# Down weights of an expert as two requests of 1 MB, each issued and waited for by halves

**Profile.** How to read it: one execution, slowest core, us unless ns; L and a number is a source line. 1 busy time by engine, 2 the same in 40 slices (tenths; PEclk the granted TensorE clock), 3 DMA queues, 4 the chain that set the end, 5 groups by cost and what they waited for, 6 DMA issues and landing times.

```text
span 1429.0 us, 29665 instructions
## 1 busy us (share of the span) xinstructions
PE 1092.0 (76%) x12801; PEld 641.5 (45%) x12801; DVE 475.9 (33%) x1238; ACT 253.1 (18%) x667; POOL 117.8 (8%) x172
## 2 busy tenths in 40 slices
PE   6999998789666676666667899998666767667574
PEld 4577898455323233233334566655232333333242
DVE  3635565553212212112122443434212212122123
ACT  3223332211101101010112241111111010111112
POOL 3000396100000000000001010100000000000000
PEclk9999999898988878888887898999878888788788
DMA  9532500698999999999999155379999999999994
GB/s 334 164 103 71 122 4 4 212 422 346 427 427 432 427 429 428 427 432 427 428 427 337 45 155 170 117 321 422 428 425 429 429 427 431 427 428 430 426 428 207
DMA packets 70221, 463.53 MB, mean 324 GB/s; under 512 B 12050, under 2 KB 32796, under 8 KB 45116
## 3 DMA queue, kind: packets, MB, share of 16 engines
q1 hardware_dynamic: 68492, 456.01, 78.3%
q0 software_dynamic: 1648, 6.33, 1.6%
HBM read 455.73 MB, written 6.59 MB: 324 GB/s over the span
## 4 chain that ended last, share of the span: by engine, by line
PE 47%; DMA 44%; DVE 5%; issue 2%; ACT 1%; SPq 1%; POOLq 0%; DVEq 0%; POOL 0%; ACTq 0%
DMA slot<-in_exp_w_up 42%; PE bank L775 11%; PE bank L1282 6%; PE bank L1274 5%; PE bank L1076 5%; PE bank L1289 4%; PE bank L1139 3%; DMA slot<-in_exp_w_down 2%; PE bank L980 2%; PE bank L971 1%; PE bank L745 1%; PE bank L825 1%; PE bank L997 1%; PE bank L945 1%; SPq L376 1%
## 5 line engine op out<-in xcount | busy, mean ns | idle before, releaser
L1282 PE MATMUL bank<-slot,arena 128*32 128x256 f32 x3968 | 305.8, 434 | 217.9 <-DMA slot<-in_exp_w_up 217.2
L1282 PEld LDWEIGHTS bank<-slot,arena 128*32 128x32 f32 x3968 | 131.3, 123 | 369.0 <-issue 177.4
L1476 ACT COPY arena<-bank 32x256 f32<-32x256 f32 x252 | 91.6, 364 | 633.4 <-PE bank L1289 631.2
L1274 PE MATMUL bank<-h,arena 128*32 128x256 f32 x1536 | 140.7, 518 | 20.1 <-DVE arena L1833 20.1
L1837 DVE STREAM_TRANSPOSE arena<-bank 128x256 f32<-128x256 f32 x64 | 28.9, 451 | 337.2 <-PE bank L1274 337.2
L1289 PE MATMUL bank<-slot,arena 128*32 128x256 f32 x1984 | 121.4, 386 | 5.8 <-DMA slot<-in_exp_w_down 5.8
L1274 PEld LDWEIGHTS bank<-h,arena 128*32 128x32 f32 x1536 | 66.9, 150 | 87.4 <-issue 49.9
L1337 PE MATMUL bank<-arena 128*128 128x512 f32 x128 | 70.9, 640 | 32.8 <-ACT arena L1476 22.7
L590 POOL TENSOR_SCALAR arena<-arena 128x1 f32<-128x1 f32 (+2 forms) x18 | 4.6, 255 | 1027.5 <-ACT h L1453 988.5
L1289 PEld LDWEIGHTS bank<-slot,arena 128*32 128x32 f32 x1984 | 65.6, 113 | 52.2 <-issue 11.1
L2234 DVE TENSOR_TENSOR x<-bank,x 128x512 f32<-128x512 f32 x64 | 44.1, 691 | 125.2 <-PE bank L1337 124.9
(11 more groups left out here) (399 smaller groups left out, 1249.4 us busy)
## 6 DMA issues: line engine op xcount, KB each, us to landing
slot<-in_exp_w_up SPq DMA_DIRECT2D x124, 2048.0 KB, 21.4
slot<-in_exp_w_down SPq DMA_DIRECT2D x62, 2048.0 KB, 17.0
slot<-in_w_in SPq DMA_DIRECT2D x6, 1536.0 KB, 7.2
slot<-in_w_out SPq DMA_DIRECT2D x4, 2048.0 KB, 7.9
arena<-in_exp_w_up SPq DMA_DIRECT2D x4, 2048.0 KB, 25.9
slot<-in_w_in SPq DMA_DIRECT2D x3, 2048.0 KB, 10.4
slot<-in_w_in SPq DMA_DIRECT2D x5, 1024.0 KB, 7.9
slot<-in_w_mem_kv SPq DMA_DIRECT2D x2, 2048.0 KB, 13.9
```

The lines of the kernel that those rows point to most:

```text
L1274: last = pe.matmul(ps[0][strip * CAP:(strip + 1) * CAP, 0:DW], G[:, t, :], h[:, t, strip * DW:(strip + 1) * DW], start=(t == 0), stop=(t = ...
L1282: last = pe.matmul(ps[bank][strip * CAP:(strip + 1) * CAP, 0:2 * FW], xs[par][:, k, :], up_cols(wup[slot_j], k, strip), start=(k == 0), st ...
L1476: last = act.copy(Y4[CAP * j:CAP * (j + 1), DW * u:DW * (u + 1)], ps[6 + j % 2][CAP * u:CAP * (u + 1), 0:DW])
```

**Starting point.**

- three runs: 1434.06 us median (1431.86 to 1434.8)
- profiled execution, its own time: 1430.63 us
- span of the profile: 1429.0 us
- TensorE matmul busy: 1092.0 us, 76%
- chain that ended last: PE 47%, DMA 44%; `slot<-in_exp_w_up` alone 42%
- idle of the up products (L1282) on up weights: 217.2 us
- idle of the down products (L1289) on down weights: 5.8 us
- down requests into the slots: 62 of 2048 KB, 17.0 us to landing (median)
- up requests into the slots: 124 of 2048 KB, 21.4 us to landing (median)

**Computes.**

```python
    def run_block(args):
        xb, e = args
        gu = xb @ w_up[e]                     # w_up[e]: 1024 x 1024
        return (jax.nn.silu(gu[:, :EXPERT_FF]) * gu[:, EXPERT_FF:]) @ w_down[e]   # w_down[e]: 512 x 1024
...
    contrib = rows.reshape(n_blocks * MOE_BLOCK, D)[dest] * flat_gate[order][:, None].astype(h.dtype)
    y = jnp.zeros((N, D), h.dtype).at[flat_tok[order]].add(contrib)
```

**Patch.** The down weights of a slot are requested as two halves of 1 MB, for two down products each, with a semaphore each. SyncE requests the first half when two of the four down products that read the old one are done, and the second after the other two. TensorE waits for a half only ahead of the two products that read it. In each partition a request now reads 8 KB in a row where it read 16 KB. The third expert's down weights were two requests before and keep their one wait.

```diff
+        def load_down_half(sp, e, sl, l, u, sem):
+            fs = slice(u * FF // 256, (u + 1) * FF // 256)
+            to = wdn[sl][:, fs, :] if sl < THIRD else wdn_third[u]
+            sp.dma_start(to, A["exp_w_down"][l, bass.ds(e, 1)].rearrange("e (p k) n -> p (e k) n", p=128)[:, fs, :]).then_inc(sem, 16)
+
+        def load_down(sp, e, sl, l, sems):
+            for u, sem in enumerate(sems):
+                load_down_half(sp, e, sl, l, u, sem)
...
-                load_down(sp, 1, 1, l, s["wdn1"])
+                load_down(sp, 1, 1, l, (s["wdna1"], s["wdnb1"]))
...
-                load_down(sp, 0, 0, l, s["wdn0"])
+                load_down(sp, 0, 0, l, (s["wdna0"], s["wdnb0"]))
...
-                    sp.wait_ge(s["m_down"], UNITS_DOWN * (NE * l + after + 1))
-                    load_down(sp, e, j, l, s[f"wdn{j}"])
+                    for u in range(2):
+                        sp.wait_ge(s["m_down"], UNITS_DOWN * (NE * l + after) + (u + 1) * UNITS_DOWN // 2)
+                        load_down_half(sp, e, j, l, u, s[f"wdn{'ab'[u]}{j}"])
...
-                    pe.wait_ge(s[f"wdn{sl}"], 2 * loaded if sl == THIRD else loaded)
                     for f in range(FF // 128):
+                        if sl == THIRD and f == 0:
+                            pe.wait_ge(s["wdn2"], 2 * loaded)
+                        elif sl < THIRD and f % 2 == 0:
+                            pe.wait_ge(s[f"wdn{'ab'[f // 2]}{sl}"], loaded)
                         down_f(sl, f, 6 + par).then_inc(s["m_down"], 1)
```

More of the change, by code:

```diff
@@ L129 @@
 logit_ps logits gate_e gates rank_ps flag
-wupa0 wupa1 wupa2 wupb0 wupb1 wupb2 wdn0 wdn1 wdn2 m_up m_down m_G m_xg_ps m_xs h_zero m_tanh m_q m_act m_actT m_nat m_nat_dve m_hit m_S4 m_S4T_ps m_S4T m_add_ps m_add
+wupa0 wupa1 wupa2 wupb0 wupb1 wupb2 wdna0 wdna1 wdnb0 wdnb1 wdn2 m_up m_down m_G m_xg_ps m_xs h_zero m_tanh m_q m_act m_actT m_nat m_nat_dve m_hit m_S4 m_S4T_ps m_S4T m_add_ps m_add
 rgath0 rgath1 rcomb0 rcomb1 rw0 r_pe0 r_act0 r_dve0 ryw0
@@ L523, in _ @@
                     load_up(sp, 0, THIRD, l, (s[f"rw{l}"],) * 2)
-                    load_down(sp, 0, THIRD, l, s[f"rw{l}"])
+                    load_down(sp, 0, THIRD, l, (s[f"rw{l}"],) * 2)
                     with sp.Fori(1, NE) as e:
@@ L528, in _ @@
                         load_up(sp, e, THIRD, l, (s[f"rw{l}"],) * 2)
-                        load_down(sp, e, THIRD, l, s[f"rw{l}"])
+                        load_down(sp, e, THIRD, l, (s[f"rw{l}"],) * 2)
                 with sp.Else():
```

**Estimate beforehand.** Where the change acts, expert weight transfers were taken to bound the kernel (DMA share 1.01, 429 GB/s). 1434.06 - 2.9 (layer ends) + 0.9 (lost rate) = 1432.1 us, between 1428.8 and 1437.0.

**After the run.** The edit hardly moved the run time (+0.29%).

The changed kernel takes 1435.48 us in the median (1430.29 to 1441.06, 20 runs), the kernel before 1432.32 us (1425.25 to 1436.82, 20 runs). The ratio is 1.0029, with a 95% interval of 1.0016 to 1.0042: 2.3 to 6.0 us slower.

What follows compares the result with a forecast made beforehand.

Steps and rivals of the forecast that it cites:

- I allow 0.3%, about 1 us: Down transfers of the 62 experts, 303 us at 429 GB/s: halved runs per partition lose 0.3% of rate, about 1 us.
- The way to slower that the prediction named: Down transfers: 404 and 399 GB/s in third-slot stretches as the 1 MB rate, some 18 us more, 1449 us; slower overall 0.18.
- a seam between stages: Third-slot down halves: other reading of 404 and 399 against 429 GB/s, not the rate of 1 MB requests; no own chance.
- Issuing half of the down weights earlier brings nothing in the steady part: Between a stage's first and last transfer: earlier issue only lengthens a full queue; no gain from it or the split wait.
- The gain at the ends: End of each layer, last expert's down products: first half starts before the second lands; 1.5 and 1.4 us, together 2.9 us.
- The sum for layer 1: Layer 1's last down products: 16 matmuls from 1409.3 to 1411.1, the others to 1412.9 instead of 1414.4; 1.5 us saved.

**Why the prediction was wrong.**

The forecast was 1432.1 us, 2.0 us less than the 1434.06 us that it started from. The measured 1435.48 us lies inside the stated range, 1428.8 to 1437.0, but it is slower than before by a ratio of 1.0029 (1.0016 to 1.0042), and slower had been given a chance of 0.18.

- **The main cause is the size of the pieces.** The change halves the run that each partition reads for the down weights, from 16 to 8 KB, and in the stages bound by transfers the rate falls from 428 or 429 to 426 GB/s. With single requests of 2 MB in 8 KB pieces it is 425 or 426 GB/s as well, so the number of requests is not the cause; with 4 KB pieces 420 to 423 GB/s, and that kernel is slower by a ratio of 1.0094 (1.0071 to 1.0116). The two long stretches lose 4.9 us with 8 KB pieces and 12.5 us with 4 KB pieces. Spread evenly over the 16 DMA engines, that is 496 extra pieces for each in the first case (62 experts x 128 / 16) and 1520 in the second (24320 / 16), so an estimated 10 and 8 ns of an engine's time for each piece.
- **The failed step: "I allow 0.3%, about 1 us"** of lost rate for the halved runs, a size for which the prediction gave no reason. It was the right term with the wrong size: 4.9 us of the 303 us that the down bytes take, or 1.6%. That alone turns the saving of 2.0 us that was forecast into a loss of 2.0 us. The way to slower that the prediction named had the mechanism right and its size wrong the other way: it took 404 and 399 GB/s from stretches of 3 and 2 us as the rate of smaller requests, and 18 us from that. Both are lower than even 4 KB pieces show over 80 to 100 us (420 to 423), so they are not the rate of 8 KB pieces; the prediction had itself named a seam between stages as the other reading.
- **Issuing half of the down weights earlier brings nothing in the steady part.** That held: the DMA engines are busy throughout before and after (share 1.01), and TensorE's wait for up weights is 218.2 us, beside 217.2 us before (214.5 in a second trace). The two long stretches take 474.9 and 464.7 us in the changed kernel, and 476.2 and 464.5 us with pieces of the same size and the old issue and waits.
- **The gain at the ends was 2.9 us in the prediction, 1.5 in layer 1 and 1.4 in layer 0.** In layer 0 the stretch from the last up products to the first sum shrank from 14.2 and 14.3 to 12.1 to 12.4 us in three kernels with halves, 2.1 us. But it was 12.9 and 13.8 us in the two kernels with single requests in smaller pieces, so part may be scatter. The sum had kept the lengths of the last products, 3.15 and 3.54 us, which TensorE ran at a granted clock of 0.59 and 0.53; in the changed kernel they took 1.93 and 2.10 us at 1.00, after a shorter wait. In layer 1 the same stretch shrank only from 14.3 and 13.8 us to 13.4 in the changed kernel and to 14.1 with the last expert alone halved.
- **The sum for layer 1 ended at the last product, and the path goes on.** Behind that product TensorE jumps over the overflow code. The sums begin 2.6 to 3.0 us after an instruction packet in the changed kernel, in both traces of the kernel before and with the last expert alone halved. Without that code there is no such packet, the gap between the last products and the sums fell from 2.56 to 1.08 us, and the stretch from 13.4 to 11.9 us. In the first trace of the kernel before, the one that the forecast was made from, the gap was 1.08 us and ended with VectorE's copies. In a second trace its last products did not wait for weights, ended sooner, and the gap was 2.11 us: products that end sooner mostly wait longer.
- **What was given back behind it:** in the changed kernel's trace the stretch from the first sum to the end is 1.3 us longer (14.9 beside 13.5 us), its first four matmuls taking 3.12 us where they took 1.96, at a granted clock of 0.77 on average. That is one trace: with the last expert alone halved they took 1.96 us after a wait of 2.50 us.
- **The balance:** 4.9 us lost in the rate, 2.1 us gained at layer 0's end, 0.7 us at layer 1's (14.1 to 13.4), 1.3 us lost in the slower sums: 3.4 us slower, beside 0.29% of 1432.32 us, 4.2 us (2.3 to 6.0), as measured. The first term is alike in three kernels and both layers, and the gain in layer 0 in three kernels; the two others rest on one trace each, and the stretch ahead of the expert weights, 0.6 to 1.3 us longer in the changed kernel's trace, is left out. With the last expert alone halved the kernel has no loss of rate (428 to 429 GB/s) and a ratio of 1.000 (0.9986 to 1.0014).

**What to carry to other kernels.**

Where transfers set the time, ask first how long the run of bytes in one partition becomes when a request is split: pieces of 8 KB instead of 16 KB for a third of the bytes cost about 0.5% of the rate here, at the same bytes and an always full queue. A finer wait can pay only where the data really come last, here once at the end of a stage and not 62 times; even there it did not show in the kernel's time. Follow the path beyond the product that ends sooner to what releases the next step; here, in one of the two layers, it was code behind a jump.

**What the runs showed of the hardware that was not expected.**

- Requests that fill 64 of 128 partitions: two of 1 MB in the place of one of 2 MB brought layer 0's expert stage from 428 or 429 to 295 and 266 GB/s in two stretches of 100 us, with the DMA engines' share at 1.01 and 1.00, and the kernel to 1963.05 us at the quickest (2048.76 us in the median). In its section "Door 1: The DMA port swizzle (why `[64,N]` ≈ `[32,N]`)", the page "SBUF — State Buffer" of the Trainium skill gives the first 64 partitions, and likewise the last 64, half of the ports that 128 reach. The fall agrees in direction; that the ports are the cause was not tried.
- Loading code behind a jump: the sums of layer 1 begin about 2.6 us after the instruction packet in the changed kernel, and with the skipped code left out the gap ahead of them falls from 2.56 to 1.08 us. In its section "Instruction fetch mechanics", the page "Runtime: NRT & Kernel Launch" of the Trainium skill says that a taken branch to code that is not loaded stalls until that code is fetched. The traces of layer 1 agree; behind the like jump in layer 0 there is no gap.
- The granted clock in the sums is not set by the wait ahead of them alone. After 2.56 us without a matmul it was 0.77 on average from 1416 to 1421 us in the changed kernel. After 2.50 us it was 1.00, the higher of the two levels (2.4 GHz), with the last expert alone halved (1416.4 to 1421 us), and after 2.11 us it was 1.00 in the second trace of the kernel before. The changed kernel and that second trace:

```profile
1416.00:1421.00 5.00, 3.00 (x4) 0.82 (x4) 1.06 (x2) 0.24 (x1) 0.00 (x0) 0.77 0.01 3
```

```profile
1414.40:1419.00 4.60, 4.42 (x16) 1.47 (x16) 3.05 (x6) 1.15 (x2) 0.47 (x2) 1.00 0.02 4
```

In the kernel with single requests of 8 KB pieces it was 0.53 after 1.81 us (1424.7 to 1428.3 us), where it had been at the lower level, 1.2 GHz, before (0.50 from 1422 to 1424.7 us). What decides it stays open.
